# Carrying an expert's scatter over the loop's edge in the MoE stage of a two-layer decoder trunk

## The reference, cut to what is changed

Two layers of a decoder trunk for 256 tokens of width 1024, all in float32. Each layer has an attention mixer and then a mixture of experts with 16 experts, of which every token uses two. Every expert has three 1024x1024 matrices (4 MB each), so that the expert stage of one layer reads 201 MB of weights.

## Time and profile before

| | |
|---|---|
| median of three runs | 1200.9 us (1196.27 to 1200.99) |
| the profiled execution's own time | 1195.83 us |
| its span in the profile | 1194.1 us |
| PE busy | 1134.8 us, 95% of the span |
| DVE, ACT busy | 431.7 us (36%), 173.1 us (15%) |
| read from HBM | 437.79 MB, 367 GB/s over the span |

### The profile page before, as it was taken

How to read it: one execution, slowest core, us unless ns; L and a number is a source line. 1 busy time by engine, 2 the same in 40 slices (tenths; PEclk the granted TensorE clock), 3 DMA queues, 4 the chain that set the end, 5 groups by cost and what they waited for, 6 DMA issues and landing times.

```text
span 1194.1 us, 13832 instructions
## 1 busy us (share of the span) xinstructions
PE 1134.8 (95%) x5646; PEld 523.8 (44%) x5646; DVE 431.7 (36%) x768; ACT 173.1 (15%) x338; POOL 8.1 (1%) x36
## 2 busy tenths in 40 slices
PE   6997999999999999999889989999999999999997
PEld 5984443333333333333379854433333333333332
DVE  4645243232222332232276571533222323322223
ACT  3416200000000000000044161100000000000000
POOL 2000000000000000000000000000000000000000
PEclk9999999999999999999999999999999999999999
DMA  9678259999999999999995382799999999999996
GB/s 359 175 294 319 104 225 425 429 428 428 429 429 428 429 428 428 429 429 429 415 353 189 143 338 85 314 428 429 426 429 428 429 429 429 428 428 428 429 429 267
DMA packets 53903, 439.28 MB, mean 368 GB/s; under 512 B 14192, under 2 KB 14192, under 8 KB 29296
## 3 DMA queue, kind: packets, MB, share of 16 engines
q1 hardware_dynamic: 53872, 438.85, 88.8%
HBM read 437.79 MB, written 1.05 MB: 367 GB/s over the span
## 4 chain that ended last, share of the span: by engine, by line
PE 84%; DMA 8%; DVE 4%; ACT 2%; issue 1%; SPq 1%; another core or an unknown queue 0%; DVEq 0%; ACTq 0%
PE bank L1493 49%; PE bank L1390 8%; PE bank L1430 5%; PE bank L1472 4%; PE bank L1505 4%; DMA ring<-in_moe_w_gate 4%; DMA ring<-in_moe_w_up 4%; PE bank L1385 3%; PE bank L1537 1%; PE bank L1481 1%; PE bank L1307 1%; PE bank L1218 1%; PE bank L1530 1%; PE bank L1400 1%; PE bank L1258 1%
## 5 line engine op out<-in xcount | busy, mean ns | idle before, releaser
L1493 PE MATMUL bank<-ring,work 128*64 128x512 f32 x2304 | 510.8, 594 | 11.1 <-DVE work L1190 6.3
L1493 PEld LDWEIGHTS bank<-ring,work 128*64 128x64 f32 x2304 | 161.6, 137 | 343.2 <-issue 327.3
L1180 DVE TENSOR_SCALAR work<-work 128x512 f32<-128x512 f32 x32 | 13.6, 426 | 456.2 <-ACT work L768 456.2
L1182 DVE RECIPROCAL work<-work 128x512 f32<-128x512 f32 x32 | 107.3, 3353 | 1.1
L771 ACT ACTIVATE attention<-bank 128x512 f32<-128x512 f32 x32 | 19.1, 597 | 531.2 <-PE bank L1493 531.2
L1472 PE MATMUL bank<-x_sb,root_y 128*64 128x512 f32 x272 | 65.6, 604 | 2.2 <-DVE root_y L1074 2.2
L1187 DVE TENSOR_TENSOR work<-bank,work 128x512 f32<-128x512 f32 x32 | 22.1, 691 | 113.1 <-PE bank L1493 113.1
L1493 PE MATMUL bank<-ring_over_qk,work 128*64 128x512 f32 x256 | 57.7, 593 | 2.5 <-DMA ring_over_qk<-in_moe_w_gate 2.5
L1493 PE MATMUL bank<-ring_over_v,work 128*64 128x512 f32 x256 | 57.6, 592 | 0.0
L1493 PE MATMUL bank<-ring_spare,work 128*64 128x512 f32 x256 | 57.6, 592 | 0.0
L1430 PE MATMUL bank<-ring,hn 128*128 128x512 f32 x128 | 55.7, 594 | 1.2 <-ACT hn L684 0.7
(11 more groups left out here) (218 smaller groups left out, 936.6 us busy)
## 6 DMA issues: line engine op xcount, KB each, us to landing
ring<-in_moe_w_gate SPq DMA_DIRECT2D x48, 2048.0 KB, 27.0
ring<-in_moe_w_up SPq DMA_DIRECT2D x48, 2048.0 KB, 29.1
ring<-in_moe_w_down SPq DMA_DIRECT2D x48, 2048.0 KB, 27.6
ring_over_qk<-in_moe_w_gate SPq DMA_DIRECT2D x16, 2048.0 KB, 30.3
ring_over_v<-in_moe_w_up SPq DMA_DIRECT2D x16, 2048.0 KB, 30.1
ring_spare<-in_moe_w_down SPq DMA_DIRECT2D x16, 2048.0 KB, 30.8
ring<-in_ab_w_in SPq DMA_DIRECT2D x12, 1024.0 KB, 14.1
ring<-in_c_w_in SPq DMA_DIRECT2D x12, 1024.0 KB, 14.5
```

Source lines behind the costliest of these rows:

```text
L1182: nc.vector.reciprocal(sig, sig).then_inc(s.gate_step, 1)
L1493: last = mm(b[SLOTS * half:SLOTS * (half + 1), :], left(h, k), expert_rhs(slot, k, half), start=(h == 0 and k == 0), stop=(h == 1 and k == ...
```

```diff
@@ ACT, ahead of its loop
+                act.wait_ge(s.giveT_ready, 1)
+                for h in range(2):
+                    last = act.activation(y[:, T * h:T * (h + 1)], giveT[1][:, :], ACT.Copy)
+                last.then_inc(s.y_out, 1)
                 with act.Fori(0, last_quad + 1) as quad:
@@ DVE, ahead of its loop
                 route(layer)
                 make_give(layer, 0)
+                nc.vector.memset(giveT[1][:, :], 0.0).then_inc(s.giveT_ready, 1)
                 dve.wait_ge(slots_ready, layer + 1)
@@ DVE, behind its loop
-                    dve.wait_ge(s.scattered, last_quad * (4 * QUAD) + (4 * (QUAD - 1) + q + 1))
+                    dve.wait_ge(s.scattered, last_quad * (4 * QUAD) + (4 * QUAD + q + 1))
@@ PE, in its loop
                         pe.wait_ge(s.xt_ready, now)
-                        if k >= 1:
-                            pe.wait_ge(s.giveT_ready, turns(quad, k))
+                        pe.wait_ge(s.giveT_ready, turns(quad, k + 1))
                         tokens = lambda h, c: xT[:, c, h, :]
...
                         last.then_inc(s.hidT_psum, 1)
-                        if k >= 1:
-                            scatter(turns(quad, k), k - 1)
+                        scatter(turns(quad, k + 1), k - 1)
                         pe.wait_ge(s.hidT_ready, now)
...
-                    scatter(turns(quad, QUAD), QUAD - 1)
+                scatter(turns(last_quad, QUAD + 1), QUAD - 1)
```

## The result

| | before | after |
|---|---|---|
| median of six runs | 1200.95 us (1196.27 to 1201.15) | 1207.38 us (1206.35 to 1212.1) |
| ratio, 95% interval | | 1.0079 [1.0063, 1.0095] |
| own time and span of the profiled execution | 1195.83, 1194.1 us | 1209.69, 1208.0 us |

The change made the kernel slower by 0.6 to 1.0%, 7.6 to 11.4 us. The lines of the changed kernel that answer to those of before follow. First the waits of PE (engine, line, releaser: us in total, times, longest); L1498 is the weights' matmul (L1493 before), L1510 the scatter (L1505 before).

What follows compares the result with a forecast made beforehand. The prediction took the weight loads on the full DMA engines as the bound, with PE close behind. Per layer 2.73 us of wait plus 1.0 of clock, twice, gave 7.5 us on 1200.9: 1208.4 us, range 1200.5 to 1212.

Steps and rivals of the forecast that it cites:

- The bound and the cover: Expert loops: full DMA stream sets each layer's end, first released load plus fixed stream and tail, hiding PE's 7.1 us saving.
- The wait at the head: Loop's head: PE's first gate matmul waits for DVE's memset behind `make_give` and starts 2.73 us later in each layer.
- The clock: First unit of each loop: PE's 3.6 us of idleness lowers its clock, costing 1.0 us a layer, bounds 0 and 1.33.
- The sum: Both layers: 2.73 + 1.0 = 3.73 us each, 7.5 us in all, median 1208.4 us, 0.6% slower.
- In the loop: PE's waits for `y` and `hidT`: 5.5 us removed, one 1.99 us scatter added, net 3.5 us a layer, hidden by the stream.
- The first turn's down units: First turn of each quad: down starts 1.20 us later, still in time for the loads, so cost 0.
- absorbed: Rival: PE, not the loads, sets the layer's end; +0.2 us, 1201.3 in all; loads' waits in last turn vanish; chance 0.16.
- faster: Rival: the wait at the head costs nothing and the 7.1 us count, 1193.8 us; SP's first issue below 178; chance 0.05.
- No clock fall: Rival at the loop's head: the clock falls in neither layer, 1206.4 us; chance 0.12.

Runs made afterwards that it cites:

- e1: Changed kernel with the memset that gives the first `giveT_ready` moved ahead of `leave_tokens`, so PE doesn't wait for it; 1198.74 us, ratio 1.0005 to the kernel before.
- e6: e1 with only the first half of each down unit loaded and read twice by PE; 1182.4 us, ratio 0.9865 to the kernel before.
- e9: Kernel before, with only SP's first reload of each layer held back until PE has used the second unit; 1207.4 us, one run.
- e8: e1 with the first reload split, its first half issued halfway through the first unit, and one unread matmul in each routing wait; 1200.99 us, ratio 1.0014.
- e10: Kernel before, with only the first reload split in two, the first half issued when PE is halfway through the first unit; 1198.95 us, one run.
- e3: Changed kernel with three unread matmuls of 128x512 laid into PE's wait at the loop's head; 1205.93 us, ratio 1.0066 to the kernel before.
- e2: Kernel before, its loop unchanged, with only DVE's memset behind `make_give` and PE's wait for it added; 1208.77 us, ratio 1.0104.
- e7: Changed kernel with only the first half of each down unit loaded and read twice by PE; 1192.04 us, ratio 0.9945 to the kernel before.
- e4: Changed kernel with ten more 128x256 memsets on DVE ahead of the one PE waits for; 1215.26 us, ratio 1.0152 to the kernel before.

## Why the prediction was right

**The bound and the cover: right.** The stream set the end of each layer. With the change's saving and without its wait the time stayed (e1), with a thin stream the saving came out (e6), and a delay of SP alone came through (e9). But "the issue of the first load plus a stream of fixed length" held for delays only: an issue 1.7 us earlier moved nothing (e8, e10). The forecast was of a delay and didn't need the other side.

**The wait at the head: right in kind, 2.73 us predicted, 2.92 found (e3).** The memset itself was 0.27 us, as estimated from the two others. But I counted only 0.2 us for it beyond `make_give`, for an overlap that it doesn't have: it starts at 177.88, where `make_give` ends. And PE starts 0.25 us behind its end, not the 0.13 that followed `xT`.

**The clock: right in kind, 1.0 us predicted, 1.69 found, above the bound of 1.33.** This is the term that was mis-sized, for two reasons. The bound was read from the gather of 8 matmuls in the trace's count alone, but in before the low clock went on behind it, into the next two; of the first layer, then of the second:

```profile
170.18 1.13 PE L1452 MATMUL bank<-x_sb,ident 128*128 128x512 f32 x2
...
760.60 1.45 PE L1452 MATMUL bank<-x_sb,ident 128*128 128x512 f32 x2
```

With these 0.32 us the fall cost 1.65 us in before too, nearly the 1.69 of the changed kernel. And the 1.0 was taken because part of the low stretch could pass before PE starts; none did, since the clock fell only after PE had started, in the first layer some 1 us after. The Trainium skill's rule ("TensorE: Matmul & The Clock Gate", "Why this matters for your kernels") that after such an idle gap PE is back at half its clock agrees with five of six idle stretches of 3.8 to 3.9 us here (two each in the changed kernel, e2 and e7), and not with e7's second layer.

**The sum:** 9.2 us by the trace in place of 7.5, within the ratio's 7.6 to 11.4. That the forecast of 1208.4 lies within 1.0 us of the median, 1207.4, is partly luck: by the terms as measured 1200.95 + 9.2 is 1210.2, and the runs of both kernels scatter by some 5 us. The 7.5 itself lies just under the lower end of the measured interval.

**In the loop: the cover right, the size wrong.** 4.5 us a layer are saved, not 3.5, for the overlaps shown with e6. **The first turn's down units:** 1.07 us later, and no gap: the stream of e1 is that of before within 0.25 us.

**The rivals** fell: "absorbed" and "faster" with the waits for loads, which grew to 12.9 us where the one asked that they vanish, and with SP's issue at 184.14 where the other asked for less than 178. "No clock fall" would have been e3, +5.8 us.

## What to carry to other kernels

Where loads run without a gap from the first buffer set free to the last byte, ask of an edit first whether it delays that first issue: here a delay came through one for one, an earlier issue gained nothing, and waits saved further on turned into waits for loads. A value that a loop now needs at its first turn belongs ahead of everything on its engine that the first turn doesn't need: moving one memset some way up made 9 us of difference. And take the distance between starts, not busy plus idle, when counting what an edit saves on a pipelined engine.

## What the runs showed of the hardware

- **The clock after idleness is not the same each time.** After 3.8 us of idle time 32 matmuls took 8.78 us in one layer and 7.09 in another of the same kernel (e7). After 7.7 us they took 9.36 and 9.84 (e4). With three matmuls that nobody reads in the gap they took 7.09 both times (e3). In the changed kernel the clock fell only when PE was at work again: 1.00 from 178.5 to 179.0 us and 0.50 from 179.5 on, where PE had started at 178.40. After the 7.7 us it was at 0.50 before PE started.
- **Starting a stream earlier with half a unit shortened nothing:** it ran at 325 to 358 GB/s for 6 us (e10), where the kernel before ran at 431 to 437 with whole units, and e9 at 431 with two issued together.
- **A memset that waits for the one ahead costs more than it is long:** ten of 0.27 us each took 3.80 us (e4).
